# Late pairs loaded and multiplied in a new order, two units of the first pair loaded outside the ring

### Which function is being tuned?

```python
h2 = rms_norm(x, g_ffn_norm[i])
x = x + moe(h2, w_router[i], b_router[i], w_gate_up[i], b_gate_up[i], w_down[i], b_down[i])
h3 = rms_norm(x, g_ple_norm[i])
ple_gate = jax.nn.sigmoid(h3 @ w_ple_gate[i])
x = x + ple_gate * (p[i].astype(x.dtype) @ w_ple_proj[i])
return rms_norm(x, g_final)
# one expert:
act = swiglu_clamped(xblk @ w_gate_up[e] + b_gate_up[e])
return act @ w_down[e] + b_down[e]
```

### Which lines change?

Two units of the first pair's up weights (6 and 7 of the ring) are loaded into `late` and `B[1]` instead, and their place in the ring takes a chunk of pair 1 from the start (`LATE_PLACES`, `OUTSIDE`). The loads of `b_down` and `g_final` into `late` wait for the first pair's up product. The embedding's product moves from turn 13 to turn 9, and with it the moment at which the ring loses one of its ten places. The branch on more than 64 tokens stands after turn 14 and ahead of pair 15. Pair 15 has no turn of its own like the others: its gather, bias and up product come after the branch, its transposed activations and those of pair 14 have buffers of their own, the down weights of both are loaded in three parts (half, quarter, quarter) on semaphores of their own, and the last quarter of pair 15 is multiplied one column half after the other, so that reading, scatter, accumulation and the transposes of x go by column halves.

```diff
-LATE_PLACES = (8, 9) if UNITS == 2 else (4,)
+LATE_PLACES = (8, 3, 9)
+OUTSIDE = (6, 7)
...
-ROUTE_TURN, BIAS_TURN, EMBED_TURN = 11, 12, 13
+ROUTE_TURN, BIAS_TURN, EMBED_TURN = 11, 12, 9
...
         free = [(0, at) for at in LATE_PLACES]
-        free += [(f + UNITS, FINE_UNITS[f] // UNITS) for f in range(0, FINE, UNITS)]
+        free += [(f + UNITS, FINE_UNITS[f] // UNITS) for f in range(0, FINE, UNITS) if FINE_UNITS[f] not in OUTSIDE]
...
+        last_actT = ring[:, P_UNIT, 0:D]
...
+        held_actT = {PAIRS - 2: ring[:, P_UNIT, D:2 * D], PAIRS - 1: last_actT}
+        half_down = sem("half_down")
+        last_rows = sem("last_rows")
...
+        def fine_place(unit):
+            if unit in OUTSIDE:
+                return (late, B[1])[OUTSIDE.index(unit)][:, :]
+            return ring[:, unit, :]
...
+        def late_load(pair, down, part, h):
+            part += 0 if not down else UPS // 2 if pair == PAIRS - 2 else UPS // 2 + 3
+            return late_loads[2 * part + h]
+        def late_ready(eng, pair, down, part, h):
+            semaphore, base = late_load(pair, down, part, h)
+            eng.wait_ge(semaphore, base + 16)
...
             sp.wait_ge(pool_psum, 4)
+            load_fine(OUTSIDE[0])
             load_fine(12)
...
             sp.wait_ge(branch_read, 4)
-            if UNITS == 2:
-                load_big(1, 0, False)
+            load_big(1, 0, False)
+            sp.wait_ge(mT_psum, 4)
+            load_fine(OUTSIDE[1])
             load_early(4)
-            for unit in (8, 9, 10, 11, 6, 7):
-                load_after_piece(unit)
+            for unit in range(8, 12):
+                wait_for_piece(unit)
+                load_fine(unit)
+            for unit in (6, 7):
+                wait_for_piece(unit)
+            load_big(1, 1, False)
             sp.wait_ge(logitT_psum, 1)
             for q in range(len(LATE_PLACES) - 1, UPS):
                 load_big(1, q, False)
             for q in range(DOWNS):
...
-            for turn in range(2, PAIRS):
+            for turn in range(2, PAIRS - 1):
...
-            for q in range(DOWNS):
-                load_big(PAIRS - 1, q, True)
...
-            more_pairs("sp", sp, body, skipped, before=(used, ALL_USED))
+            more_pairs("sp", sp, body, skipped, before=(used, used_down(first, PAIRS - 3)))
+            def load_late_down(pair, h, part):
+                start, columns = ((0, DOWN_ROWS), (DOWN_ROWS, DOWN_ROWS // 2), (DOWN_ROWS + DOWN_ROWS // 2, DOWN_ROWS // 2))[part]
+                g = chunk_number(pair, 2 * (start // DOWN_ROWS) + h, True)
+                sp.wait_ge(used, RING.free_at[g])
+                first_row, j = P * DOWN_ROWS * (start // DOWN_ROWS), start % DOWN_ROWS
+                w = t["w_down"][0, 2 * pair + h, first_row:first_row + P * DOWN_ROWS, :]
+                w = w.rearrange("(p j) n -> p j n", j=DOWN_ROWS)[:, j:j + columns, :]
+                to = place(RING.place[g])[:, j * D:(j + columns) * D].rearrange("p (j n) -> p j n", j=columns)
+                sp.dma_start(to, w).then_inc(late_load(pair, True, part, h)[0], 16)
+            for q in range(UPS):
+                g = chunk_number(PAIRS - 1, q, False)
+                sp.wait_ge(used, RING.free_at[g])
+                load_up(RING.place[g], q // 2, 2 * (PAIRS - 1) + q % 2, late_load(PAIRS - 1, False, q // 2, q % 2)[0])
+            for pair in (PAIRS - 2, PAIRS - 1):
+                for part in range(3):
+                    for h in range(2):
+                        load_late_down(pair, h, part)
...
+            def late_down(pair, chunks, bank):
+                lhsT = held_actT[pair].rearrange("p (k s) -> p k s", k=KD)
+                for c in chunks:
+                    if c % 2 == 0 and c != 2:
+                        for h in range(2):
+                            late_ready(pe, pair, True, max(0, c // 2 - 1), h)
+                    both(first, pair, down_weights, lhsT, c, D, bank, c % DOWN_ROWS == DOWN_ROWS - 1)
...
-            pe.wait_ge(first.up_read, PAIRS)
-            scatter_weights(first, PAIRS - 2)
-            scatter(first, PAIRS - 2)
-            act_to_width(first, PAIRS - 1, 1)
-            scatter_weights(first, PAIRS - 1)
-            down(first, PAIRS - 1, 0)
-            pe.wait_ge(first.acc_done, 4 * (PAIRS - 1))
-            scatter(first, PAIRS - 1)
+            pe.wait_ge(first.up_read, PAIRS - 1)
+            scatter_weights(first, PAIRS - 3)
+            act_to_width(first, PAIRS - 2, 1)
+            scatter(first, PAIRS - 3)
             def body(j, e, low):
-                pe.wait_ge(first.acc_done, 4 * PAIRS)
+                pe.wait_ge(first.acc_done, 4 * (PAIRS - 2))
+                pe.wait_ge(first.actT_ready, 2 * (PAIRS - 1))
...
-            pe.wait_ge(x_ready, 2 * TILES + 4)
-            for j in range(4):
-                transpose_bank(x, j, j, xT_psum)
+            pe.wait_ge(first.acc_done, 4 * (PAIRS - 2))
+            gather(first, PAIRS - 1)
+            pe.wait_ge(first.actT_ready, 2 * (PAIRS - 1))
+            up_bias(first, PAIRS - 1)
+            gate_up(first, PAIRS - 1)
+            late_down(PAIRS - 2, range(4), 4)
+            pe.wait_ge(first.hg_ready, 2 * PAIRS)
+            act_to_width(first, PAIRS - 1, 6)
+            scatter_weights(first, PAIRS - 2)
+            late_down(PAIRS - 2, range(4, KD), 4)
+            pe.wait_ge(first.actT_ready, 2 * PAIRS)
+            scatter(first, PAIRS - 2)
+            late_down(PAIRS - 1, range(4), 0)
+            scatter_weights(first, PAIRS - 1)
+            late_down(PAIRS - 1, range(4, 6), 0)
+            last_lhsT = last_actT.rearrange("p (k s) -> p k s", k=KD)
+            for h in range(2):
+                late_ready(pe, PAIRS - 1, True, 2, h)
+            for n in range(2):
+                for c in (6, 7):
+                    for h in range(2):
+                        last = mm(ps[h * BLOCK:(h + 1) * BLOCK, n, :], last_lhsT[:, c, h * BLOCK:(h + 1) * BLOCK],
+                                  down_weights(first, PAIRS - 1, h, c)[:, n * N:(n + 1) * N], False, c == KD - 1)
+                        if n and c == KD - 1:
+                            last.then_inc(used, 1)
+                if n == 0:
+                    last.then_inc(half_down, 1)
+            pe.wait_ge(first.acc_done, 4 * (PAIRS - 1))
+            pe.wait_ge(first.st_ready, PAIRS)
+            for i in range(4):
+                n, tile = i // 2, i % 2
+                if n:
+                    pe.wait_ge(last_rows, 1)
+                else:
+                    pe.wait_ge(first.os_ready, PAIRS)
+                mm(ps[:, SUM_BANKS[i], :], scatterT[:, tile * P:(tile + 1) * P],
+                   slot_rows[:, n * N:(n + 1) * N], True, True).then_inc(first.scattered, 1)
+            for n in range(2):
+                pe.wait_ge(first.acc_done, 4 * (PAIRS - 1) + 2 * n + 2)
+                for j in (2 * n, 2 * n + 1):
+                    transpose_bank(x, j, j, xT_psum)
             project(PLE_BLOCK, tail_parts, 4, lambda part: (hT_ready, KD + 2 + 2 * part + 2))
             project_by_tile(PLE_BLOCK + 1, tail_parts, 6, gate_first_tile)
...
-            e.dma_start(b_down, t["b_down"][0]).then_inc(late_loaded, 16)
-            e.dma_start(g_final, t["g_final"].unsqueeze(0).to_broadcast([P, D])).then_inc(late_loaded, 16)
...
+                if turn == 1:
+                    e.wait_ge(used, FINE)
+                    e.dma_start(b_down, t["b_down"][0]).then_inc(late_loaded, 16)
+                    e.dma_start(g_final, t["g_final"].unsqueeze(0).to_broadcast([P, D])).then_inc(late_loaded, 16)
...
-            read_actT(first, PAIRS - 1, 1)
-            read_down(first, PAIRS - 1, 0)
+            def hold_actT(pair, bank):
+                for half in range(2):
+                    e.wait_ge(first.act_xposed, 2 * pair + half + 1)
+                    nc.scalar.copy(held_actT[pair][:, half * N:(half + 1) * N], ps[:, bank + half, :]).then_inc(first.actT_ready, 1)
+            hold_actT(PAIRS - 2, 1)
...
-            e.wait_ge(used, ALL_USED)
-            split_hi(PARTS * PLE_BLOCK + PARTS)
-            high(tail_parts, xT_psum, 8, G_PLE, hT_hi, bank=0)
-            split_hi(PARTS * PLE_BLOCK + PARTS + 1)
+            sigmoid(first, PAIRS - 1)
+            hold_actT(PAIRS - 1, 6)
+            read_down(first, PAIRS - 2)
+            e.wait_ge(half_down, 1)
+            nc.scalar.copy(slot_rows[:, 0:N], ps[:, 0, :]).then_inc(first.os_ready, 1)
+            e.wait_ge(used, ALL_USED - DOWNS)
+            split_hi(PARTS * PLE_BLOCK + 2)
+            for part in range(PARTS):
+                high(tail_parts, xT_psum, 8, G_PLE, hT_hi, 0, (2 * part, 2 * part + 1))
+                split_hi(PARTS * PLE_BLOCK + part + 3)
...
-            read_weights(first, PAIRS - 2)
-            make_weighted(first, (N_EXPERTS - 2, N_EXPERTS - 1))
-            accumulate(first, PAIRS - 2)
-            read_weights(first, PAIRS - 1)
-            accumulate(first, PAIRS - 1)
```

(72 more changed lines are left out.)

### Where does the old version spend its time?

The page is one execution under the profiler, slowest core; times in us unless marked ns, Lnnn a source line. Parts: engine busy times, 40 slices in busy tenths (PEclk is TensorE's granted clock), DMA queues, the critical chain, the costliest instruction groups (busy, mean ns, idle before and its releaser), DMA issues.

```text
span 1231.7 us, 12386 instructions
## 1 busy us (share of the span) xinstructions
PE 1142.1 (93%) x5342; PEld 587.1 (48%) x5343; DVE 391.9 (32%) x618; ACT 202.8 (16%) x273; POOL 8.4 (1%) x20
## 2 busy tenths in 40 slices
PE   7999999999999998989898989898989889999887
PEld 6788888873344342434342433433333334343335
DVE  6964765631132121213030302121222222221126
ACT  6454544430000010101010100000000000000024
POOL 0000010000000000000000000000000000000000
PEclk9999999989999999999999999999999989999999
DMA  9855356888999999999999999999999999999960
GB/s 347 313 172 166 126 191 197 336 372 351 428 426 428 427 427 428 427 427 429 426 427 430 426 427 430 426 426 430 427 427 428 425 428 426 429 427 427 430 275 34
DMA packets 56058, 457.21 MB, mean 371 GB/s; under 512 B 5306, under 2 KB 6714, under 8 KB 30210
## 3 DMA queue, kind: packets, MB, share of 16 engines
q1 hardware_dynamic: 54192, 453.26, 89.0%
q10 hardware_dynamic: 1810, 3.14, 0.8%
HBM read 455.34 MB, written 1.05 MB: 371 GB/s over the span
## 4 chain that ended last, share of the span: by engine, by line
PE 64%; DMA 31%; DVE 3%; ACT 1%; issue 0%; SPq 0%; DVEq 0%; POOLq 0%; POOL 0%; ACTq 0%
PE ps L614 62%; DMA ring<-in_w_gate_up 22%; DMA ring<-in_w_down 8%; PE ps L910 1%; DVE w_split L1343 1%; PE ps L621 1%; DMA ring<-in_w_in 1%; ACT B L1230 0%; PE ps L927 0%; SPq L511 0%; DVE over_xn L1351 0%; DVE ring L1628 0%; DVE ring L1398 0%; DVE ring L1500 0%; DVE B L1582 0%
## 5 line engine op out<-in xcount | busy, mean ns | idle before, releaser
L614 PE MATMUL ps<-ring,B 128*64 128x512 f32 (+1 forms) x3120 | 692.1, 598 | 59.9 <-DMA ring<-in_w_gate_up 44.0
L614 PEld LDWEIGHTS ps<-ring,B 128*64 128x64 f32 (+1 forms) x3120 | 237.9, 140 | 499.2 <-issue 495.5
L1581 DVE TENSOR_SCALAR B<-ps 128x1024 f32<-128x1024 f32 x16 | 19.6, 1224 | 474.9 <-PE ps L910 448.7
L614 PE MATMUL ps<-w_split,over_BhT 128*128 128x512 f32 x480 | 151.6, 392 | 2.5 <-DVE ring L1402 1.6
L1343 DVE TENSOR_TENSOR w_split<-ring,w_split 128x1024 fp32r<-128x1024 f32 x87 | 104.6, 1223 | 68.6 <-ACT w_split L1098 66.6
L1226 ACT COPY B<-ps 128x512 f32<-128x512 f32 x32 | 17.2, 588 | 565.2 <-PE ps L910 565.2
L1098 ACT CAST w_split<-ring 128x1024 fp32r<-128x1024 f32 x87 | 90.0, 1052 | 101.9 <-PE ps L614 99.4
L614 PE MATMUL ps<-w_split,over_xn 128*128 128x512 f32 x256 | 99.7, 389 | 0.0
L614 PEld LDWEIGHTS ps<-w_split,over_BhT 128*128 128x128 f32 x480 | 89.3, 188 | 21.7 <-DVE ring L1402 2.0
L614 PE MATMUL ps<-B,const 128*128 128x512 f32 x128 | 61.9, 628 | 2.1 <-ACT B L1230 2.1
L614 PE MATMUL ps<-const,xn 128*128 128x128 f32 x512 | 62.1, 281 | 0.2 <-DVE const L1559 0.2
(11 more groups left out here) (157 smaller groups left out, 458.3 us busy)
## 6 DMA issues: line engine op xcount, KB each, us to landing
ring<-in_w_gate_up SPq DMA_DIRECT2D x120, 2048.0 KB, 36.5
ring<-in_w_down SPq DMA_DIRECT2D x64, 2048.0 KB, 34.5
ring<-in_w_in SPq DMA_DIRECT2D x28, 1024.0 KB, 6.3
ring<-in_w_gate_up SPq DMA_DIRECT2D x16, 1024.0 KB, 9.3
ring<-in_w_branch SPq DMA_DIRECT2D x8, 1024.0 KB, 7.2
ring<-in_w_out SPq DMA_DIRECT2D x4, 1024.0 KB, 5.0
ring<-in_w_ple_gate SPq DMA_DIRECT2D x4, 1024.0 KB, 23.4
const<-in_const ACTq DMA_DIRECT2D x1, 1592.0 KB, 9.0
```

Of the source, the lines that this page charges most:

```text
L614: return pe.matmul(out, lhsT, rhs, start=start, stop=stop, skip_group_check=True)
L1581: step(ve.tensor_scalar(gate, two_banks(0), LIMIT, None, ALU.min))
```

### How long did it take before?

| | |
|---|---|
| median of 3 runs | 1235.3 us (1233.23 to 1235.87) |
| the profiled execution's own time | 1233.47 us |
| span of the profile | 1231.7 us |
| TensorE busy | 1142.1 us (93%) |
| VectorE, ScalarE busy | 391.9 us (32%), 202.8 us (16%) |
| DMA, mean over the span | 371 GB/s, 457.21 MB |
| chain that ended last | TensorE 64%, DMA 31%, VectorE 3%, ScalarE 1% |
| granted clock, mean | 0.982 |

### Faster or slower?

About level: a run takes 0.47% less time than it did.

The changed kernel takes 1229.29 us (median of 7 runs, 1228.13 to 1229.75) against 1235.3 us before (7 runs, 1232.19 to 1236.34): ratio 0.9953, 95% interval 0.9941 to 0.9965. The profiled execution's own time is 1228.23 us, its span 1226.4 us (1231.7 us before); TensorE is busy for 1144.6 us (93%), the DMA moves 373 GB/s on the mean, the mean granted clock is 0.979. It is faster by half a per cent; 17 us were forecast, 6 came.

What follows compares the result with a forecast made beforehand. Transfers were taken to bound the kernel from about turn 3 to the end. Bytes 3.4 us earlier and less work behind the last landing together made 17 us less, a span near 1214.5 us; forecast 1218 us, from 1211 to 1226.

Steps and rivals of the forecast that it cites:

- the queue of loaded chunks covers the serial start of turn 15: Turn 15's serial start, estimated 11 us without TensorE taking a chunk, would be covered by a queue of some 39 us.
- the last landing: Last down weights at the end: near 1180.4 us before the change, 1177.0 us after it.
- The floor: End of the down products: the last landing at 1177.0 us plus some 1.8 us of products, so done at 1178.8 us.
- The earlier bytes: Start, gap at 272 to 282 us: 2 MB more land, 4.9 us, minus 1.5 us for late vectors, net 3.4 us.
- The tail: After the last product at 1178.8 us: accumulation done about 1182, gate products from about 1184, span ending near 1214.5 us.
- The rival of the shorter ring: From turn 9, one place fewer plus turn 15's serial head empty the queue; ends near 1240 us; slower given 0.07.

### Why was the prediction wrong?

The direction was right, and the size was wrong by a factor of almost three: 17 us were forecast, 6 came. The experts go in 16 pairs, 0 to 15, and a pair's weights arrive in chunks of 2 MB: the up weights first, then the down weights. The main cause of the measured outcome: after its last wait for a transfer, at 1104.1 us, TensorE needs 85.7 us for its own work, pauses of 4.6 us between engines included, until the last down product ends at 1189.9 us, while the transfers of that stretch land by 1182.7 us. So the last product ends only 1.8 us earlier than before; 3.3 us more come from the shorter way from there to the gate products. Of the 11.9 us of span that the forecast missed, 11.1 lie at the end of the last product (1178.8 us forecast).

**The step that failed: the queue of loaded chunks covers the serial start of turn 15.** That start, the head, is the scatter of pair 13, its accumulation, and the selection and the gather of pair 15, in which TensorE takes no chunk. I let the end follow 1.8 us of products behind the last landing, because TensorE takes a chunk faster than one lands, and never summed TensorE's own work over that stretch: 8.6 us for the rest of pair 13's down product, 14.8 us of the head (11 us were estimated, without 1.3 us of transposes ahead of the scatter), 27.5 us for the up product, 34.8 us for both down products with the transposes, a read and a scatter between them, 85.7 us together. That is more than the 78.6 us that the transfers need (1182.7 - 1104.1), and the last product ends 7.2 us behind the last landing, not 1.8 us.

Two runs on the changed kernel show it. With pair 15's gather done twice in the head, 4.9 us more, the last product ended 5.7 us later and the kernel took 1233.2 us. With 3.1 MB less to transfer, the last weights landed 7.2 us earlier, at 1175.4 us, which is even ahead of the 1177.0 us of the forecast, and the last product still ended at 1189.8 us (1228.7 us).

**The floor was mis-sized too.** TensorE did catch up in the up product: when it began pair 14's down product at 1155.2 us, the first half of those weights had landed 2.2 us before. But even a head of no length would not have given 1178.8 us for the last product. With the gather put back into turn 14 the up product started 5.9 us earlier, but the last product ended only 1.7 us earlier (1227.1 us): TensorE then waited until 1153.3 us for the first half of pair 14's down weights. With three quarters of that transfer cut as well, the wait went, the last product ended at 1186.9 us and the kernel took 1224.8 us. With the gather in turn 14 and the scatter of pair 14 narrowed instead, TensorE waited until 1172.8 us for the first half of pair 15's down weights, and nothing was gained (1228.2 us). Behind each of these halves stands more work of TensorE than the transfers behind it take to land: 34.8 us against 29.4 us (1182.7 - 1153.3) behind the first, 14.6 us (0.4 + 2 x 7.1) against 9.9 us (1182.7 - 1172.8) behind the second. In this order of loads the product can hardly end before 1187.4 us, the estimate 1172.8 + 14.6.

**The last landing was placed 3.7 us too early.** I counted the gate weights' 4.2 MB back from the end of the traffic and got 1180.4 us. Issue and time to landing of that very transfer say 1184.1 us in the kernel before. By the rates at the end (374, 322, 223, 79 GB/s in slices of 3.3 us from 1182.5 us on) only some 2.7 MB were moved after 1184.1 us. So about 1.5 MB of the gate weights had moved ahead of the last byte of the down weights: neighbours in the queue overlap. As the run with 3.1 MB less shows, this did not set the measured end.

**The earlier bytes: 3.4 us forecast, 1.4 us at the last landing.** What ate the rest, by its size, is a new stop at 313 to 322 us: the rate falls to 320 and 350 GB/s in two slices of 4.5 us where about 428 stand around them, 2.0 us of transfer. SyncE waits there for TensorE to free a place, 15.3 us at the longest. The room outside the ring serves pair 0 alone; once that pair is used up, the ring is full at its old size. No run took this stop away, so its share is not shown. The moved loads of the final gain and the biases cost what the forecast had taken off for them: they are issued at 356 us, and the rate shows 350 and 339 GB/s in two slices of 1.8 us near 360 us, where about 430 stand around them. The Trainium skill, "DMA: Bandwidth & Descriptors", section "Issuing engines are not separate DMA queues", says that DMAs started by different engines run on the same 16 DMA engines and interleave; here, between 355 and 362 us, 0.13 MB issued by ScalarE land among 2.64 MB of SyncE's, as it says. What these edits of the start are worth in time was not settled: with the two units loaded in the ring and the two late vectors loaded early again, the kernel took 1229.7 us, 0.4 us more by the medians and 2.1 us by the spans.

**The tail was right in size.** From the last product to the end I forecast 35.7 us (1214.5 - 1178.8); 36.5 us were measured, against 40.0 us before. Reading, scatter and transposes by column halves and the branch gone from there (before, 1.6 us lay between the last accumulation, which ended at 1197.4 us, and the first transpose) go with the 3.3 us up to the gate products; they were not separated by a run. And the branch only moved: at its new place TensorE stands still for 3.35 us, on the path as well. By the trace it waits there for VectorE, whose last accumulation, branch (1.5 us) and selection end 0.3 us before TensorE goes on; but with nothing left to wait for, in the run with the gather in turn 14, it stood still for 3.84 us.

**The rival of the shorter ring did not come.** The ring, one place shorter from turn 9 on, could have emptied the queue and cost a few us a turn. But the DMA rate is 427 to 429 GB/s in every stretch of 100 us from 400 to 1100 us in both kernels.

### What carries over to other kernels?

When transfers bound a kernel, sum for its last stretch both sides, the transfers and the compute engine's own work from its last wait on, serial heads included; the larger one sets the end, and being faster per chunk need not make up for a late start. The floor is not "last landing plus a little": for every landing in the tail, add the work that stands behind it, and take the largest sum. And before a cost is taken off the path, look how far behind the next limit stands: here it stood 2.2 us behind, and 5.9 us of head gave 1.7 us.

### What did the hardware show that I had not expected?

At the branch on a value that is loaded into a register, TensorE stood still for 3.84 us with nothing to wait for that the profile shows, in the run with the gather in turn 14; 3.52 and 3.44 us in the two other runs with that order. VectorE passes the same branch in about 1.5 us. In all seven traces with the branch at this place, one 16 KB transfer of an instruction queue starts 0.7 to 1.1 us into TensorE's pause, and the next matmul starts 1.5 to 1.7 us after that transfer's end (1119.1 and 1120.6 us in the run with the 3.84 us). That TensorE waits there for its code fits this; no run tested it, and the trace does not tell for which engine the transfer is.

A short pause can cost twice, though not always. Stretches of two runs, first the kernel after, then the one with the narrow scatter (us; TensorE busy; granted clock; DMA share; GB/s):

```profile
1117.90:1121.20 3.30, 0.01 (x1) 0.98 1.06 439
1121.20:1126.50 5.30, 5.30 (x32) 0.69 0.98 410
1126.50:1127.60 1.10, 1.10 (x5) 1.00 1.05 447
```

```profile
1161.50:1168.70 7.20, 7.14 (x34) 1.00 1.00 426
1170.90:1172.80 1.90, 0.04 (x1) 0.95 0.98 410
1172.80:1181.50 8.70, 8.64 (x33) 0.81 1.01 408
```

After a pause of 3.3 us the gather runs at a mean granted clock of 0.69 and takes 5.39 us, where the 32 matmuls of pair 14's gather took 3.74 us; after one of 1.9 us, 32 products run at 0.81 and take 8.65 us for 7.09 us. Both stretches are mixes of the two levels, 1.2 and 2.4 GHz. The Trainium skill, "TensorE: Matmul & The Clock Gate", Part 1, puts it so: "the default state is throttled, and activity releases the throttle"; the rows agree, the clock falls behind a pause (0.69, 0.81) and is back while TensorE is at work (1.00 in the third row). In the kernel after, pauses of 1.7 and 2.7 us that ended at 1074.9 and 1084.6 us left the next 32 products at 7.09 us, so not every pause is paid for in this way. In the kernel after, this costs some 3.2 us of TensorE's 85.7 us: 1.6 us in the first product behind the wait at 1104.1 us (8.66 us at a granted clock of 0.81) and 1.65 us in the gather.
